# Second layer's last weight blocks in two fp32r parts, rotary sums in PSUM, and a rearranged last norm, in a two-layer hybrid attention encoder

**Profile.** How to read it: one execution, slowest core, us unless ns; L and a number is a source line. 1 busy time by engine, 2 the same in 40 slices (tenths; PEclk the granted TensorE clock), 3 DMA queues, 4 the chain that set the end, 5 groups by cost and what they waited for, 6 DMA issues and landing times.

```text
span 743.2 us, 12426 instructions; the slowest of 8 cores (741.1 to 743.2 us)
## 1 busy us (share of the span) xinstructions
PE 725.3 (98%) x4810; PEld 691.9 (93%) x4810; DVE 379.5 (51%) x898; ACT 279.7 (38%) x670; POOL 360.2 (48%) x333
## 2 busy tenths in 40 slices
PE   9999999999999999999999999999999999999996
PEld 7999999999998999999999999999888899978885
DVE  4955776676889887677311101112156325573421
ACT  5544765656554545454101101101312324443201
POOL 2544786565866348768554550760881025331000
PEclk9999999999999999999999999999999999999999
DMA  8433215102121032121222220324534045596870
GB/s 245 152 107 123 88 56 159 67 29 78 56 82 51 27 117 78 55 65 59 80 63 86 66 77 29 116 83 135 205 114 149 1 126 183 177 310 228 252 228 29
DMA packets 26075, 82.31 MB, mean 111 GB/s; under 512 B 3969, under 2 KB 4737, under 8 KB 26018
## 3 DMA queue, kind: packets, MB, share of 16 engines
q1 hardware_dynamic: 26018, 81.52, 33.9%
HBM read 79.76 MB, written 5.82 MB: 115 GB/s over the span
## 4 chain that ended last, share of the span: by engine, by line
PE 87%; DVE 8%; ACT 3%; issue 2%; POOL 0%; DVEq 0%; POOLq 0%; ACTq 0%
PE acc L925 20%; PE acc L926 20%; PE acc L927 20%; PE acc L986 7%; PE acc L966 3%; PE acc L1066 2%; PE acc L1053 2%; PE acc L1249 2%; PE acc L1238 2%; PE acc L938 2%; DVE pt L1684 1%; PE acc L1028 1%; PE acc L1029 1%; DVE rc L1632 1%; PE acc L1041 1%
## 5 line engine op out<-in xcount | busy, mean ns | idle before, releaser
L925 PE MATMUL acc<-hTb,w_hi 128*128 128x320 f32 x576 | 178.9, 311 | 0.0
L926 PE MATMUL acc<-hTb,w_hi 128*128 128x320 f32 x576 | 178.0, 309 | 0.0
L927 PE MATMUL acc<-hTb,w_lo 128*128 128x320 f32 x576 | 178.0, 309 | 0.0
L804 POOL TENSOR_TENSOR w_lo<-w_raw,w_hi 128x1024 fp32r<-128x1024 f32 x59 | 146.1, 2477 | 5.2 <-ACT w_hi L1281 0.9
L798 POOL TENSOR_SCALAR w_hi<-w_raw 128x1024 fp32r<-128x1024 f32 x52 | 56.8, 1092 | 122.2 <-DMA w_raw<-weights 122.2
L926 PEld LDWEIGHTS acc<-hTb,w_hi 128*128 128x128 f32 x576 | 108.2, 188 | 0.0
L925 PEld LDWEIGHTS acc<-hTb,w_hi 128*128 128x128 f32 x576 | 108.2, 188 | 0.0
L927 PEld LDWEIGHTS acc<-hTb,w_lo 128*128 128x128 f32 x576 | 108.1, 188 | 0.0
L871 POOL TENSOR_SCALAR s<-s,small 128x640 f32<-128x640 f32 (+1 forms) x48 | 37.6, 783 | 86.1 <-DVE small L1672 85.9
L855 POOL TENSOR_TENSOR bm<-bias,pad_f 128x640 f32<-128x640 f32 (+1 forms) x48 | 74.4, 1550 | 0.9
L925 PE MATMUL acc<-w_hi,hTb 128*128 128x256 f32 (+1 forms) x216 | 66.6, 309 | 0.3 <-DVE qb L1599 0.3
(11 more groups left out here) (225 smaller groups left out, 1570.4 us busy)
## 6 DMA issues: line engine op xcount, KB each, us to landing
w_raw<-weights SPq DMA_DIRECT2D x94, 512.0 KB, 4.7
wy_raw<-weights SPq DMA_DIRECT2D x12, 512.0 KB, 7.0
bias<-bias_dram SPq DMA_DIRECT2D x16, 320.0 KB, 4.9
xt<-x SPq DMA_DIRECT2D x8, 512.0 KB, 11.9
wo_raw<-weights SPq DMA_DIRECT2D x6, 512.0 KB, 8.9
bias_dram<-ext_dram SPq DMA_DIRECT2D x1, 2560.0 KB
xr<-x SPq DMA_DIRECT2D x5, 512.0 KB, 9.4
wx_raw<-weights SPq DMA_DIRECT2D x4, 512.0 KB, 10.0
```

Of the source, the lines that this page charges most:

```text
L804: pool.tensor_tensor(lo, raw, hi.bitcast(F32), ALU.subtract).then_inc(lo_pool, 1)
L925: pe.matmul(dst, stat[0], mov[0], start=first, stop=False)
L926: pe.matmul(dst, stat[0], mov[1], start=False, stop=False)
L927: return pe.matmul(dst, stat[1], mov[0], start=False, stop=last)
```

**Old kernel.**

- time before, median of 3: 745.46 us (745.31 to 745.81)
- profiled execution: time, span of the slowest core: 744.94 us, 743.2 us
- spans of the 8 cores: 741.1 to 743.2 us
- mean granted TensorE clock: 0.997 to 0.998
- busy: PE, PEld, DVE, ACT, POOL: 725.3, 691.9, 379.5, 279.7, 360.2 us
- DMA: 82.31 MB, mean 111 GB/s

**Task.**

```python
for l in range(DEPTH):                                   # DEPTH = 2, D_MODEL = 1024
    h = rmsnorm(x, norm_g[l])
    proj = einsum('bsd,de->bse', h, w_in[l])
    qa, ka, va, za, qb, kb, vb, zb, ga, gb = split(proj, split_idx)
    ya = chunked_relbias_attention(qa, ka, va, rel_bias[l])           # 8 heads, 8 chunks of 64 to the left
    ya = einsum('bse,ed->bsd', ya * silu(za), w_a_out[l])
    qbr, kbr = rope(qb, positions), rope(kb, positions)
    yb = sliding_window_sink_gqa(qbr, kbr, vb, sinks[l])              # 8 query heads, 2 key heads
    yb = einsum('bse,ed->bsd', yb * silu(zb), w_b_out[l])
    merged = sigmoid(ga) * ya + sigmoid(gb) * yb
    x = x + einsum('bsd,de->bse', merged, w_out[l])
return rmsnorm(x, final_g)                                            # all in float32
```

**Patch.** The second layer's branch blocks 4 to 7 (from `PARTED` on) and all eight output blocks are now split into a high part (by ScalarE) and a low part (by VectorE) and multiplied in three passes; branch blocks 0 to 3 stay whole. Six of these blocks are split in steps 13, 14 and 16, six (`TAIL_SPLITS`) after the last step. The gated rows and the merged rows are split likewise (`gated_row_hi`, `gated_row_lo`, `merged_lo`). The four output products of 256 columns become one of 512 and two of 256. The first four output blocks are loaded one step earlier and ahead of that step's other loads. The last norm adds three of its four partial sums, and the epsilon, before the fourth is there, multiplies by the gain before the root is there, and has the last scaling and the store done in two parts by VectorE and ScalarE. The wait for the last gates moves from before the first branch product to before the fourth. The rotary products with the sine are written back to PSUM instead of SBUF. One first-layer query piece moves from step 21 to steps 26 and 27, and three filler matmuls at the start are gone.

```diff
-spread(0, k_pieces(0, 3), 18, 20)
-spread(0, q_pieces(3, [0]), 21, 21)
+spread(0, k_pieces(0, 3), 18, 21)
 spread(0, v_pieces(0, 1, [4, 5, 6, 7]), 22, 25)
-spread(0, q_pieces(3, [1]), 26, 27)
+spread(0, q_pieces(3), 26, 27)
...
+PARTED = W[1, "ab", 4]
+PARTED_AT = {OUT1: 13, OUT1 + 2: 14, PARTED: 16}
+TAIL_SPLITS = (PARTED + 2, PARTED + 3, *range(OUT1 + 4, OUT1 + 8))
...
+for n in range(BEFORE1, OUT1 + 4):
+    if whole(n) or n in TAIL_SPLITS:
+        continue
+    if n >= PARTED:
+        SPLIT_AT[1].setdefault(PARTED_AT[n - n % 2], []).append(n)
         continue
     SPLIT_AT[1].setdefault(max(FIRST_USE[n] - 2, -2), []).append(n)
...
-LOAD_AT[1][12] += range(OUT1, OUT1 + 4)
+LOAD_AT[1][11] = [*range(OUT1, OUT1 + 4), *LOAD_AT[1][11]]
 BIAS_BUFS = 2
+FIN = 576
...
+            return "act" if n <= 1 or n in IN_A or n in OUT0_LATE or (n >= BEFORE1 and n % 2) or n >= PARTED else "pool"
 
         def lo_engine(n):
-            return "dve" if n <= 1 or n == W[0, "vB", 0] or (n >= BEFORE1 and n % 2) else "pool"
+            return "dve" if n <= 1 or n >= PARTED or n == W[0, "vB", 0] or (n >= BEFORE1 and n % 2) else "pool"
...
+            if l == 1:
+                return (acc[:, 6, 0:256], acc[:, 6, 256:512], acc[:, 7, 0:256], acc[:, 0, 0:256])[f]
+            return acc[:, (0, 1, 6, 7, 5, 4, 6, 7, 5, 4)[f], :]
...
-            for half in range(2):
-                sp.wait_ge(fin_y, half + 1)
-                cols = slice(half * D // 2, (half + 1) * D // 2)
-                sp.dma_start(out[:, cols], y_fin[:, cols]).then_inc(out_s, 16)
+            sp.wait_ge(fin_y, 1)
+            sp.dma_start(out[:, 0:FIN], y_fin[:, 0:FIN]).then_inc(out_s, 16)
             sp.wait_ge(out_s, 32)
...
+            def last_root():
+
+                _, (t,), sq = ROOTS[-1]
+                means = [part_sq[:, DEPTH, t, c:c + 1] for c in range(4)]
+                pool.wait_ge(sq_done, sq - 1)
+                for c in range(2):
+                    pool.tensor_tensor(means[c + 1], means[c + 1], means[c], ALU.add).then_inc(pw_in, 1)
+                    pool.wait_ge(pw_in, ROOT1 + c + 1)
+                pool.tensor_scalar(means[2], means[2], EPS, 1.0, ALU.add, ALU.mult).then_inc(pw_in, 1)
+                pool.wait_ge(pw_in, ROOT1 + 3)
+                pool.wait_ge(sq_done, sq)
+                pool.tensor_tensor(means[3], means[3], means[2], ALU.add).then_inc(pw_in, 1)
+                pool.wait_ge(pw_in, ROOT1 + 4)
+                pool.tensor_tensor(rstd[:, DEPTH, t:t + 1], means[3], neg_half, ALU.pow).then_inc(pw_done, 1)
...
-            keep_busy(6)
+            keep_busy(5)
             h_transposes(0, 0)
-            keep_busy(6)
+            keep_busy(4)
             h_transposes(0, 1)
             keep_busy(1)
...
-            pe.wait_ge(g2_out, len(G2))
 
             def merge_transposes(c):
                 pe.wait_ge(mm_done, 3 * (KC + c) + 3)
                 if c >= 2:
-                    pe.wait_ge(mg_h, KC + c - 1)
+                    pe.wait_ge(mg_l, KC + c - 1)
                 for i in range(2):
                     mm = pe.transpose(merge_psum(c)[:, i * P:i * P + P], merged_row[:, 2 * c + i, :], ident[:, :])
                 mm.then_inc(mt_ps, 1)
 
-            def out_row(f, chunks):
-                n = OUT1 + 2 * O_UNITS[1][f][0]
+            def out_row(first, blocks, ps, chunks):
+                n = OUT1 + first
                 if chunks[0] == 0:
+                    for i in range(blocks):
+                        pe.wait_ge(*split_done(n + i))
+                for k in chunks:
+                    if first == 0:
+                        pe.wait_ge(mg_l, KC + k // 2 + 1)
+                    mm = mm3(ps[:, 0:P * blocks], [v[:, k, :] for v in mg[1]], w_side(n, blocks, k), k == 0, k == KC - 1)
+                return mm
+
+            for c, br in BRANCH_ORDER:
+                n = LATE1 + 2 * c
+                if (c, br) == (1, 1):
+                    pe.wait_ge(g2_out, len(G2))
+                if c >= 2:
+                    pe.wait_ge(*split_done(n))
+                    pe.wait_ge(*split_done(n + 1))
+                    pe.wait_ge(yg_l, 2 * HP + 4 * br + 4)
+                    pe.wait_ge(mm_done, 3 * (KC + c - 2) + br + 1)
+                else:
                     pe.wait_ge(*landed(n))
                     pe.wait_ge(*landed(n + 1))
-                    if f >= 2:
-                        pe.wait_ge(mm_done, 3 * (KC + 4))
-                for k in chunks:
-                    pe.wait_ge(mg_h, KC + k // 2 + 1)
-                    mm = pe.matmul(o_psum(1, f)[:, 0:256], mg[1][:, k, :], whole_pair(n, k), start=k == 0, stop=k == KC - 1)
-                return mm
-
-            for c, br in BRANCH_ORDER:
-                n = LATE1 + 2 * c
-                pe.wait_ge(*landed(n))
-                pe.wait_ge(*landed(n + 1))
-                pe.wait_ge(zy_done, 2 * HP + 4 * br + 4)
-                if c >= 2:
-                    pe.wait_ge(mm_done, 3 * (KC + c - 2) + br + 1)
-                for k in range(4):
-                    mm = pe.matmul(branch_psum(c, br), y1[:, 4 * br + k, :], whole_pair(n, 4 * br + k), start=k == 0, stop=k == 3)
+                    pe.wait_ge(zy_done, 2 * HP + 4 * br + 4)
+                for k in range(4 * br, 4 * br + 4):
+                    if c < 2:
+                        mm = pe.matmul(branch_psum(c, br), y1[:, k, :], whole_pair(n, k), start=k == 4 * br, stop=k == 4 * br + 3)
+                    else:
+                        mm = mm3(branch_psum(c, br), [v[:, k, :] for v in yg[1]], w_side(n, 2, k), k == 4 * br, k == 4 * br + 3)
                 mm.then_inc(yo_done, 1)
                 if br == 1 and c >= 2:
                     merge_transposes(c - 2)
             merge_transposes(2)
-            out_row(0, range(4))
+            out_row(0, 4, acc[:, 6, :], range(4))
             merge_transposes(3)
-            out_row(0, range(4, KC)).then_inc(o_done, 1)
-            for f in range(1, 4):
-                out_row(f, range(KC)).then_inc(o_done, 1)
+            out_row(0, 4, acc[:, 6, :], range(4, KC)).then_inc(o_done, 1)
+            out_row(4, 2, acc[:, 7, :], range(KC)).then_inc(o_done, 1)
+            pe.wait_ge(mm_done, 3 * (KC + 4))
+            out_row(6, 2, acc[:, 0, :], range(KC)).then_inc(o_done, 1)
...
+            for n in TAIL_SPLITS:
+                split_hi(n)
             for c in range(4):
                 act.wait_ge(mt_ps, c + 1)
-                act.activation(mg[1][:, 2 * c:2 * c + 2, :], merge_psum(c).rearrange("p (k s) -> p k s", k=2), copy,
+                act.activation(mg[1][0][:, 2 * c:2 * c + 2, :], merge_psum(c).rearrange("p (k s) -> p k s", k=2), copy,
                                scale=0.5).then_inc(mg_h, 1)
             for c in range(4):
                 act.wait_ge(x_new, len(O_UNITS[0]) + c + 1)
                 squares(2, QT[1][0], 256 * c, 256, c)
+            act.wait_ge(gained, 4)
+            act.wait_ge(pw_done, len(BY_POWER))
+            act.activation(y_fin[:, FIN:D], y_fin[:, FIN:D], copy, scale=rstd[:, DEPTH, QT[1][0]:QT[1][0] + 1]).then_inc(fin_a, 1)
+            act.wait_ge(fin_a, 1)
+            act.dma_start(out[:, FIN:D], y_fin[:, FIN:D]).then_inc(out_s, 16)
...
-                both = [v[:, 0:nt * wide * HALF] for v in rotated(n)]
-                for dst, tb in zip(both, (cos_t, sin_t)):
-                    dve.tensor_tensor(dst.rearrange("p (m g c) -> p m g c", m=nt, c=HALF), ps,
+                turned_by = rotated(n)[:, 0:nt * wide * HALF].rearrange("p (m g c) -> p m g c", m=nt, c=HALF)
+                for dst, tb in zip((turned_by, ps), (cos_t, sin_t)):
+                    dve.tensor_tensor(dst, ps,
                                       tb[:, t0:t0 + nt, :].unsqueeze(2).to_broadcast([P, nt, wide, HALF]),
                                       ALU.mult).then_inc(rope_m, 1)
...
+            def merged_lo(c):
+                cols = slice(2 * c, 2 * c + 2)
+                dve.wait_ge(mg_h, KC + c + 1)
+                dve.scalar_tensor_tensor(out=mg[1][1][:, cols, :], in0=merge_psum(c).rearrange("p (k s) -> p k s", k=2), scalar=0.5,
+                                         in1=mg[1][0][:, cols, :].bitcast(F32), op0=ALU.mult, op1=ALU.subtract).then_inc(mg_l, 1)
+
+            for n in TAIL_SPLITS[:2]:
+                split_lo(n)
             dve.wait_ge(g2_out, len(G2))
             for c in range(4):
                 cols = slice(2 * c, 2 * c + 2)
+                if c == 3:
+                    merged_lo(0)
+                if c:
+                    split_lo(TAIL_SPLITS[c + 1])
...
+            for c in range(1, 4):
+                merged_lo(c)
+            split_lo(TAIL_SPLITS[5])
             t = QT[1][0]
             for c in range(4):
-                dve.wait_ge(o_done, len(O_UNITS[0]) + c + 1)
+                dve.wait_ge(o_done, len(O_UNITS[0]) + max(c, 1))
                 xv = x_tile(1, t)[:, 256 * c:256 * c + 256]
```

(104 more changed lines are left out.)

27 lines of the change are left out of this document (17 added, 10 removed).

**Predicted.** TensorE was taken to bound the kernel to its end. Savings of 6.2 us at best, set against delays from VectorE's added splits and the loads, left 4.7 us less expected: 740.8 us, range 738.9 to 743.6.

**Effect.** Change in run time: -1.0%.

The changed kernel takes 738.20 us, median of 4 runs (737.93 to 738.49); the kernel before took 745.63 us in the same rounds (745.31 to 746.39). The ratio is 0.9899, 95% interval 0.9882 to 0.9916: 7.4 us or 1.0% faster. That is outside my range of 738.9 to 743.6, on the fast side.

A forecast was written before the change was run, and what follows sets the result against it.

The forecast's parts named there:

- The step that failed: Rotary step: sums in PSUM were said to change nothing on TensorE's path.
- busy almost without a gap: Whole kernel: the chain of waits was said to be TensorE's products almost without a gap, so their duration counts.
- Moving a query piece to even out the steps: First layer's steps: the moved piece was said to change nothing on TensorE's path.
- Output products: Second layer's output products: from 13.8 us to 11.3 us, 2.5 us less.
- Branch products: Four of the eight branch products: from 1.73 to 1.44 us each, 1.2 us less.
- The gap before them: Gap of 0.74 us before the first branch product: the wait for the last gates moves back, 0.6 us less.
- Steps with splits: Steps 13 to 16: splits delay softmax evacuations and four loads delay branch blocks, perhaps 0.5 us more.
- The idle time in the first output product: First output product: probably idles about 1 us after two of its chunks, as a low part comes late.
- The last norm: Last norm: two additions and the scaling leave the path, 0.8 us; splitting the last scaling gives perhaps 0.4 us.
- The fillers: Start of the kernel: removing filler matmuls gives up to 0.7 us.
- The way to the slower side: Steps and tail: late low parts make TensorE wait 7 us more than it saves, 747.5 us; slower given 0.04.

**Why the prediction was wrong.**

The direction was right, the size wasn't: I said 4.7 us less with a range of 738.9 to 743.6 us, and it is 7.4 us less, 738.2.

**The step that failed** is the sentence that rotary sums in PSUM change nothing on TensorE's path, for which the prediction gave no reason. They are the main cause of the result. With them alone the old kernel became 6.0 us faster (ratio 0.9919, interval 0.9890 to 0.9948); with them alone undone the new kernel was no faster than the old (ratio 1.0031, a part of it from a lower clock at the end of four cores). The rotary step ends in two sums on VectorE, and TensorE transposes what they write. With both operands in SBUF, a sum that begins while GpSimd is summing or subtracting waits until that ends: 1.67 us instead of 0.42 under a bias sum of 1.56 us. With GpSimd's operations in the same steps replaced by short fills, sums in SBUF were fast again and the first layer gained the same 5.0 us. The Trainium skill ("SBUF — State Buffer", "Who interferes with whom") gives the cause as a read port that VectorE shares with GpSimd; the runs show the wait, 1.1 to 1.2 us on average, and that an operand in PSUM avoids it. They don't show the port, nor whether GpSimd must read: the fills never ran beside a sum.

The prediction took TensorE for busy almost without a gap because its busy share was 98% and nearly all digits of the page read 9. Between 180 and 340 us it had nine stops of 0.5 to 1.9 us from the start of one instruction to the next; the changed kernel has three there. One row that the prediction used held the hint: VectorE's low parts of weight blocks, one and the same form, took from 1.22 to 2.55 us. The shortest began with GpSimd at rest, and all of the long ones under a GpSimd operation. The prediction used the spread as a price and didn't ask for its cause.

**A second part that I didn't weigh** is the order of VectorE's work at the end of the first layer's steps. A low part of gated rows, 1.64 us, stood ahead of value rows that TensorE waited for; the changed kernel takes it after them. With the old order put back alone, the first layer's steps of branch B took 104.6 us against 103.5, 1.2 us more before rounding. Half of the 1.64 us is the same wait again: the form takes 0.81 us with GpSimd at rest.

**Moving a query piece to even out the steps**: I said no effect, and there is none with sums in PSUM (170.0 against 169.8 us from the first value product of the first layer to the last of its attention steps of branch A).

**Output products**: I said 2.5 us less. From the last transposes on it is 3.5 us less, but 12 passes of 0.23 us instead of 8 records of 0.22 lie ahead of those transposes, 1.0 us more: 2.5 us, as said.

**Branch products**: I said 1.2 us less. From the first of them to the last transposes, without the output's part, it was 13.9 us on a core whose clock stayed full, against 14.7 before, 0.7 less; on the five cores whose granted clock fell to its lower level for 3.4 us after TensorE had stopped for 1.8 and 2.3 us it was about 0.5 us more than before.

**The gap before them**: I said 0.6 us less, since the wait for the last gates moves back. It grew by 1.2 us. That wait was only the last of several. Before, the gated value rows were ready 2.1 us ahead of the first branch product; now their gating begins 0.1 us ahead of it, as two low parts of VectorE stand in front of it. With the two blocks split three steps later the gap was 0.2 us, and TensorE waited among the branch products instead.

**Steps with splits**: I said 0.5 us more. It is 1.2, and 1.7 against a kernel that has the sums in PSUM and no such splits. **The idle time in the first output product**, 1 us, didn't occur: its passes follow one another at 0.23 us. The low parts there took 1.2 us with GpSimd at rest, the low end of the 1.2 to 2.5 us that I used. **The last norm**: I said 1.2 us less and it is 1.1. **The fillers**: up to 0.7 us less; the 0.4 us measured are within the scatter of that stretch. **The way to the slower side**, 747.5 us, doesn't add up as it is worded: 7 us more than is saved would be 752.5 us.

In sum, what the change does to the second layer, the norm and the start is worth 1 to 2 us and not 4.7. A kernel with the sums in PSUM and the new order of the gated rows' low parts alone took 739.17 us in its one comparable execution, against 738.20 for the whole change, and its cores at full clock had spans of 735.7 to 737.2 us against 734.1 to 736.1. I overrated what I had priced and left out what mattered.

**What to carry to other kernels.**

Where VectorE and GpSimd both work, compare each VectorE form's shortest and longest time first. If a form with two SBUF operands has a longest time that exceeds the shortest by about the length of a GpSimd operation, see whether the long ones began under one. If they did and TensorE waits for the result, try to write one operand back to the PSUM tile it came from: here that gave 6.0 us, and the multiplication that writes it took 0.42 us in the median in either place. A busy share of 98% leaves 18 us in 743: read TensorE's own gaps, stage by stage, before calling it the only bound. When work is moved from the bounding engine to two idle ones at the end of a kernel, count what those must do between two results that the bounding engine waits for; with a pair of splits moved there, VectorE was busy 10.7 of 11 us, and the wait had only moved.

**What the runs showed of the hardware.**

- A two-operand VectorE sum in SBUF that began under a GpSimd sum or difference took on average 1.1 to 1.2 us longer than the shortest of its form; `pt`'s operations, with one operand in PSUM, took 0.02 us longer on average.
- It isn't the sums alone: a low part of gated rows took 0.81 us with GpSimd at rest, 1.65 under a GpSimd operation with one operand and up to 3.03 under one with two. GpSimd waits too: a bias sum that began under a VectorE sum took 1.73 us instead of 1.56.
- In the changed kernel two stops of TensorE of 1.8 and 2.3 us within 10 us were followed on five of eight cores by 3.4 us at its lower clock level, and not on the other three. In three of its variants the granted clock was 0.81 over about the last 35 us: on all 8 cores, on four with the same two stops, and on four that had the first stop only. The profiled executions of two kernels without these stops, on the chip of two of these variants, had a mean clock of 0.997 to 0.999. What sets the 0.81 stays open.
